# Four staging tiles instead of six for the sorted tokens, and the fifth expert's down matrix loaded directly behind its gate matrix

**Profile.** One profiled execution on the slowest core, in us unless ns is written; L12 is line 12 of the kernel. 1 busy time (PEld: TensorE's weight loads), 2 busy tenths in 40 slices (PEclk: granted clock), 3 DMA queues, 4 the chain that ended last, 5 costly groups with the idle time before them and its releaser, 6 DMA issues. The chain is left out here.

```text
span 1409.6 us, 21605 instructions
## 1 busy us (share of the span) xinstructions
PE 1192.8 (85%) x9062; PEld 741.5 (53%) x9062; DVE 514.0 (36%) x1064; ACT 298.3 (21%) x564; POOL 144.3 (10%) x219
## 2 busy tenths in 40 slices
PE   5999999997996699777749999999889669977771
PEld 3444444797744576555524444454764457655450
DVE  2257732347513532111131442562461353211114
ACT  2261212215212300000033114601421230000002
POOL 0000000000000222121200000000100022211220
PEclk9999999997798799999979999999999879999996
DMA  4213141003073799999961112121037379999994
GB/s 166 78 43 110 48 156 15 2 1 121 1 297 126 277 415 414 414 417 415 408 227 60 60 60 80 40 75 30 1 120 288 135 280 416 415 416 414 415 396 189
DMA packets 98898, 283.44 MB, mean 201 GB/s; under 512 B 36249, under 2 KB 37392, under 8 KB 82418
## 3 DMA queue, kind: packets, MB, share of 16 engines
q1 hardware_dynamic: 89522, 261.05, 47.7%
q0 software_dynamic: 7552, 16.80, 3.3%
q10 hardware_dynamic: 1728, 4.21, 0.8%
HBM read 264.98 MB, written 25.43 MB: 206 GB/s over the span
## 5 line engine op out<-in xcount | busy, mean ns | idle before, releaser
L1773 PE MATMUL psum<-ring,work 128*64 128x128 f32 x3328 | 206.6, 278 | 59.4 <-issue 45.4
L1773 PEld LDWEIGHTS psum<-ring,work 128*64 128x64 f32 x3328 | 185.6, 139 | 103.8 <-issue 76.6
L2448 PE MATMUL psum<-ring,work 128*128 128x512 f32 x448 | 192.8, 592 | 0.0
L501 PE MATMUL psum<-ring,work 128*128 128x512 f32 x416 | 179.4, 593 | 1.6 <-PEq L262 1.0
L2448 PEld LDWEIGHTS psum<-ring,work 128*128 128x128 f32 x448 | 85.0, 190 | 106.7 <-issue 106.7
L501 PEld LDWEIGHTS psum<-ring,work 128*128 128x128 f32 x416 | 78.9, 190 | 100.5 <-issue 99.7
L1865 ACT ACTIVATE work<-psum 128x128 f32<-128x128 f32 x62 | 17.2, 278 | 407.9 <-PE psum L1773 407.9
L1783 PE MATMUL psum<-ring,work 128*64 128x512 f32 x416 | 98.5, 594 | 2.7 <-DVE work L2047 2.2
L1383 PE MATMUL psum<-work 128*128 128x512 f32 x192 | 85.2, 593 | 3.5 <-PEq L1098 1.8
L2058 DVE COPY work<-psum 128x512 f32<-128x512 f32 x62 | 42.9, 691 | 95.2 <-PE psum L1783 95.2
L2047 DVE COPY work<-psum 128x128 f32<-128x128 f32 x64 | 18.6, 291 | 139.1 <-PE psum L1778 139.0
(11 more groups left out here) (543 smaller groups left out, 1458.1 us busy)
## 6 DMA issues: line engine op xcount, KB each, us to landing
ring<-in_moe_w_gate SPq DMA_DIRECT2D x52, 1024.0 KB, 23.3
ring<-in_moe_w_up SPq DMA_DIRECT2D x52, 1024.0 KB, 23.2
ring<-in_moe_w_down SPq DMA_DIRECT2D x52, 1024.0 KB, 23.4
work<-in_od_w_in SPq DMA_DIRECT2D x8, 2048.0 KB, 8.0
work<-in_ev_w_in SPq DMA_DIRECT2D x7, 2048.0 KB, 8.0
work<-in_moe_w_gate SPq DMA_DIRECT2D x12, 1024.0 KB, 23.7
work<-in_moe_w_down SPq DMA_DIRECT2D x12, 1024.0 KB, 24.3
work<-in_moe_w_up SPq DMA_DIRECT2D x12, 1024.0 KB, 23.9
```

The lines of the kernel that those rows point to most:

```text
L501: last = nc.tensor.matmul(bank, w[:, k, P * jj:P * jj + P], m.hT[:, k, :], start=(k == 0), stop=(k == KD - 1))
L1773: last = nc.tensor.matmul(bank[WIN * f:WIN * f + WIN, 0:P], x[:, k, :], w[:, k, P * f:P * f + P], start=(k == 0), stop=(k == KD - 1))
L2448: last = nc.tensor.matmul(bank, w[:, k, P * j:P * j + P], m.hT[:, k, :], start=(k == 0), stop=(k == KD - 1))
```

**Timings so far.**

- time, median of 3 runs: 1410.39 us (1399.63 to 1411.17)
- the profiled execution: time, and span of the trace: 1411.5 us, 1409.6 us
- mean granted TensorE clock: 0.949
- PE (matmul) busy: 1192.8 us, 85%
- VectorE, ScalarE, GpSimd busy: 514.0, 298.3, 144.3 us
- DMA moved: 283.44 MB, mean 201 GB/s
- gate, up and down loads to the ring (52 each, 1 MB): 23.3, 23.2, 23.4 us from issue to landing

**Computes.**

```python
def _hmoe(x, w_group, b_group, w_router, b_router, w_gate, w_up, w_down):
    ...
    p_top, g_idx = lax.top_k(p_grp, 1)
    fine_sel = fine[jnp.arange(ntok), g_idx[:, 0]]
    f_val, f_idx = lax.top_k(fine_sel, TOP_K_FINE)
    gate = p_top * jax.nn.softmax(f_val, axis=-1)
    eid = g_idx * EXPERTS_PER_GROUP + f_idx
    combine = jnp.sum(jax.nn.one_hot(eid, N_EXPERTS, dtype=jnp.float32) * gate[..., None], axis=1)
    for grp in range(N_GROUPS):
        sl = slice(grp * EXPERTS_PER_GROUP, (grp + 1) * EXPERTS_PER_GROUP)
        hid = jax.nn.silu(jnp.einsum('nd,edf->nef', xt, w_gate[sl])) * jnp.einsum('nd,edf->nef', xt, w_up[sl])
        hid = hid * combine[:, sl, None].astype(hid.dtype)
        y = y + jnp.einsum('nef,efd->nd', hid, w_down[sl]).astype(jnp.float32)
```

**Modification.** Staging goes through `spare[2]`, `spare[3]`, `xn[2]` and `xn[3]` alone, each used twice. The fifth down place is no longer a staging tile, so the load of expert 4's down matrix waits for no transpose and is issued behind its gate matrix. The load of its up matrix, into `xn[2:4]`, waits for all 16 half-tile transposes instead of 12. GpSimd's loop, which the diff does not show, has every gather from number `len(stages)` on wait until the tile that used its place has been turned: before, gather 6 for tile 0 and gather 7 for tile 1; after, gathers 4 to 7 for tiles 0 to 3.

```diff
-        stages = [part[:, n, :] for part in (spare, last_down, xn) for n in ((0, 1) if part is last_down else (2, 3))]
+        stages = [part[:, n, :] for part in (spare, xn) for n in (2, 3)]
         staged = [stages[n % len(stages)] for n in range(SLOTS // P)]
...
                 sp.dma_start(last_gate, gate).then_inc(arrived[IN_RING][0], 16)
-                sp.wait_ge(turned_tile, 8)
                 sp.dma_start(last_down, down).then_inc(arrived[IN_RING][2], 16)
                 for e in range(RING, LAST):
                     s, src = e % RING, expert_weights(b, layer, e)
...
                     if e == RING:
-                        sp.wait_ge(turned_tile, 12)
+                        sp.wait_ge(turned_tile, 16)
                         sp.dma_start(last_up, up).then_inc(arrived[IN_RING][1], 16)
```

**Predicted.** The prediction took the stream of expert weights, starting with the first down load behind expert 0's result, to bound each mixture. Late gathers added 3.5 us a layer, 7 us over two, other terms 0: 1417 us, range 1409 to 1424.

**Effect.** New time over old: 1.0131, so slower.

The change makes the kernel slower: 1424.30 us, the median of 4 runs (1417.34 to 1429.25), against 1405.59 us of the kernel before (1399.63 to 1411.17). The ratio is 1.0131, 95% interval 1.0096 to 1.0166: 18.7 us more where the prediction had about 7. The median of before was 1410.39 us over the three runs known at the prediction; a fourth run (1400.78) brought it to 1405.59.

The account below looks back on a forecast made before the run.

Parts of the forecast that it names:

- the 7 us: Two layers' mixtures: the stream of expert weights starts 3.5 us later in each, 7 us in all.
- What bounds the stage: Each mixture: bound by the expert weight stream, starting for good at the first down load awaiting expert 0's result (1160.09, layer 1).
- The down load ahead of the gathers delays them little: Ahead of the gathers: 1 MB (2.5 us at 416 GB/s) moves into a stretch with DMA at 0.04, little delay.
- When the last gathers go: Layer 1: gathers 6 and 7 wait for tiles 2 and 3, going at 1147.5 and 1148.8; before, the last went at 1142.09.
- When they land, and what stands behind them: Gathers land after 4.5 to 6.1 us, sharing DMA with 2 MB; last lands about 1155, turned at 1156, 3.5 us later.
- the earlier release of those 2 MB: Expert 5's gate and up loads go at about 1146.5 instead of 1148.7, into idle DMA; counted as 0.
- The clock: PE's transposes: the prediction cited 1.05 us a tile from before and had no term for a lower clock.
- the 3.5 us forecast for each layer: Last tile turned 3.5 us later, so expert 1, expert 0's down projection and the weight stream come 3.5 us later.

**Why the prediction was wrong.**

The direction was right, the size was not: about 7 us forecast, 18.7 measured. Slower by over 1%, which is what came (1.31%), had been given a chance of 0.09. That the 1424.3 us lie only just above the upper bound of 1424 is in part luck: the 7 us were added to a median of 1410.39 us, and on the 1405.59 us of all four runs they would have given 1412.6.

**What bounds the stage: right.** The prediction said that the stream of weights sets the end, and starts with the first down load behind expert 0's result. From that load to the end of the stage it is 222.7 and 224.7 us before, 222.7 and 225.4 us after. All of the loss lies ahead of it. In the stretch from which this was read, 1178 to 1200 us, PE is busy all the time too; from 1220 us on it is not, and DMA stays full (the kernel before; length, busy time by engine, granted clock, DMA share, GB/s):

```profile
1220.00:1260.00 40.00, 29.18 (x361) 20.32 (x358) 6.49 (x16) 1.39 (x5) 8.00 (x10) 0.99 1.02 415
```

With six staging tiles and expert 5's loads sent 2 us earlier, the kernel took 1407.1 us beside 1404.9 us, within its interval: what is loaded ahead of that mark is off the path, as was said.

**The down load ahead of the gathers delays them little: right.** It goes at 1126.94 in layer 1, and the first tile is turned 17.61 us after the start of the stage, 17.74 before. With the four staging tiles alone and the down load at its old place the kernel took 1427.4 us, no faster than the change. The moved load is not the cause.

**When the last gathers go: right.** Of the eight gathers, 0 to 7, the last two now wait for tiles 2 and 3. Forecast 1147.5 and 1148.8, measured 1147.83 and 1149.07. Before, the last had gone at 1142.09. Gathers 4 and 5, which now wait as well, for tiles 0 and 1, cost nothing: the 32 transposes of tiles 2 to 5 ran without a gap, in 4.20 us.

**When they land, and what stands behind them: wrong, and this is the step that failed.** The prediction took the 4.5 to 6.1 us of the gathers before as bounds for gathers that share DMA with expert 5's 2 MB. It put the landing of the last one at 1155, 8.8 us after tile 2's first transpose, with one tile left to turn at full clock, so that the last tile would be done 3.5 us later than before. It also counted the earlier release of those 2 MB as 0. The removed wait for eight half tiles had held back the fifth down load and, in SyncE's program order, expert 5's loads as well; without it those go 1 us and more ahead of gathers 6 and 7. The view of DMA queues of the kernel after, over the stretch 467.6 to 477 us of layer 0 (packets, MB, share; q1 is SyncE's loads, q0 the gathers; below, KB each and us to landing):

```profile
q1 hardware_dynamic: 288, 2.10, 57.5%
q0 software_dynamic: 288, 1.05, 27.4%
...
ring<-in_moe_w_gate SPq DMA_DIRECT2D x1, 1024.0 KB, 4.7
ring<-in_moe_w_up SPq DMA_DIRECT2D x1, 1024.0 KB, 7.5
work<-moe_x_rows,moe_x_from POOLq DMA_INDIRECT x2, 7.2
```

The two gathers, 1.05 of the 3.15 MB, take 7.2 us to land, about as long as the up load (8.8 and 9.1 us in layer 1). In layer 0 the bytes account for it: by an estimate, 3.15 MB at the 418 GB/s of the full stream are 7.5 us, and the gate load, the first to go, took 2.2 us more than its own bytes (4.7 against 2.5), 9.7 us together; from that load's issue at 467.77 to the landing of the last gather, 7.2 us after it went at 470.34, it is 9.8 us. In layer 1 the same stretch is 11.4 us; the other 1.7 us are not accounted for. The wait ended with gather 6 and not 7: tile 6 was turned from 7.2 and 8.8 us after its gather went, 8.6 and 10.2 us after tile 2's first transpose, and two tiles stood behind the wait instead of one.

With expert 5's loads held back until the tiles were turned, and nothing else changed, tile 6 was turned from 4.4 and 4.9 us after its gather went, PE's idle time ahead of tiles 6 and 7 fell from 4.5 and 6.0 us to 2.4 and 2.1 us, the delay of the first awaited down load from 16.9 to 6.3 us over both layers, and the time from 1424.3 to 1414.9 us. So without the released loads the loss would have been about the 7 us forecast, and they account for the overshoot, by the longer wait and by the lower clock behind it.

Neither of the two queues had to run empty before the other was served. In layer 1 with four staging tiles alone a gather issued at 1148.40, 0.15 us behind a gate load, landed after 9.4 us, half a microsecond ahead of that load, which took 10.1 us; the down load issued 0.58 us ahead of that gather landed after 7.9 us, 2.1 us before it did.

**The clock: left out, and the largest term of the miss.** PE's idle time was not followed to what comes behind it. In layer 1 the granted clock was 1.00 over the transposes of tiles 2 to 5 (1146.40 to 1150.50), 0.83 over the 6.03 us of idle time, 0.50 over tiles 6 and 7 (3.7 us instead of 2.1) and 0.57 over expert 1's first projection; in layer 0 it was 0.89 over the 4.45 us of idle time and 0.50 over tiles 6 and 7. From the start of expert 1 to the first awaited down load it took 7.8 and 7.4 us instead of 5.95 and 5.96. That makes 3.5 and 3.0 us of lower clock by layer. Together with the idle time the delay of that load is 4.45 + 3.45 = 7.9 us in layer 0 and 6.03 + 2.99 = 9.0 us in layer 1, 16.9 of the 18.7 us. Against the 3.5 us forecast for each layer the miss is 4.4 and 5.5 us: -0.1 and 1.4 us from the landing, 1.05 us in each from the second tile behind the wait, 3.45 and 2.99 us from the clock. With PE kept busy by 60 added transposes, whose result nothing reads, the clock stayed at 1.00, and from tile 6's first transpose to that load it took 9.62 us in both layers instead of 13.13 and 12.67. The kernel took 1418.7 us although the gathers still took 7.3 us to land; since the intervals of the two times overlap, it is the stretches that show the cost.

**The main cause of the measured slowdown** is that gathers 6 and 7 must wait for tiles 2 and 3, so that they go 7.7 and 7.5 us later in the stage (layer 1) and land behind weight loads: 10.5 us of PE's idle time over both layers, and 6.4 us of lower clock behind it, both on the path to the load with which the stream starts. The late gathers with no weights in front of them still cost 0.60% (0.36 to 0.84%), 1414.9 us.

The range of 15 us was also narrow for a kernel whose runs of one build lie 12 us apart (1399.6 to 1411.2 us).

**What to carry to other kernels.**

The wait in front of the fifth down load, which before went at 1148.30 in layer 1, also held back expert 5's loads behind it in program order: they went at 1148.72 and 1149.23 with it and at 1146.50 and 1146.87 without. Before taking a wait out, list what else it holds back, and what that will collide with. Price a transfer that shares DMA by all the bytes under way at its time, not by its landing times from a quieter stretch: here the longest gather took 7.2 and 8.8 us instead of 6.2 and 6.1. A wait of several microseconds on TensorE is to be followed one step further, to the work behind it: here, behind 4.45 and 6.03 us, tiles 6 and 7 ran at a granted clock of 0.50. And loads moved ahead of the point where the full stream (DMA share 1.02) starts gave nothing here, 1407.1 us beside 1404.9.

**What was not expected of the hardware.**

- A gather of 512 KB that went 0.66 us ahead of the weight loads had its tile turned from 5.9 us later on; the next one, 1.24 us later, from 9.45 us later on. In the four kernels with such loads beside the late gathers the longest gather of a layer took 7.2 to 9.9 us, with the loads held back 5.7 and 6.3 us.
- The clock fell once behind an idle stretch of 2.09 us (0.54, layer 1, expert 5's loads held) and not behind waits of 1.60 and 0.83 us with 1.16 us of work between them (1.00, layer 0 of the same execution). It also rises at a varying point: the 64 matmuls of expert 0's two projections took 5.79 us in layer 0 and 3.71 us in layer 1 of that execution. Its stretches (length, busy time by engine, granted clock, DMA share, GB/s) have the clock at 0.63 over the one and 1.00 over the other:

```profile
467.20:473.00 5.80, 5.80 (x66) 5.63 (x66) 0.69 (x1) 1.91 (x4) 0.94 (x1) 0.63 0.54 184
1140.70:1144.40 3.70, 3.70 (x66) 3.50 (x65) 0.69 (x1) 2.19 (x5) 0.94 (x1) 1.00 0.80 261
```
